# Expert weights stored in memory by chunk, one run of 16 KB per partition and load

**Profiler page.** The page is one execution under the profiler, slowest core; times in us unless marked ns, Lnnn a source line. Parts: engine busy times, 40 slices in busy tenths (PEclk is TensorE's granted clock), DMA queues, the critical chain, the costliest instruction groups (busy, mean ns, idle before and its releaser), DMA issues.

```text
span 1376.8 us, 24840 instructions
## 1 busy us (share of the span) xinstructions
PE 1150.5 (84%) x10036; PEld 585.8 (43%) x10037; DVE 280.3 (20%) x850; ACT 263.5 (19%) x565; POOL 7.1 (1%) x27
## 2 busy tenths in 40 slices
PE   5999999999998877886887787866686778978885
PEld 2776888788863322332332232322232223323232
DVE  2089234420241101111111011010010011011013
ACT  2132135311031211211121121111111112111121
POOL 2000000000000000000000000000000000000000
PEclk8999999999979989998999899988999889999997
DMA  9979322333459899999999999999999999999994
GB/s 367 430 323 368 136 106 78 119 146 136 162 203 367 357 416 412 367 418 417 417 390 418 418 418 418 416 417 419 417 418 418 418 410 417 418 418 418 416 420 171
DMA packets 78267, 475.66 MB, mean 345 GB/s; under 512 B 5980, under 2 KB 7388, under 8 KB 41214
## 3 DMA queue, kind: packets, MB, share of 16 engines
q1 hardware_dynamic: 76256, 472.88, 84.9%
q10 hardware_dynamic: 1982, 2.36, 0.5%
HBM read 473.13 MB, written 2.10 MB: 345 GB/s over the span
## 4 chain that ended last, share of the span: by engine, by line
PE 51%; DMA 27%; SPq 12%; DVE 5%; issue 3%; ACT 2%; DVEq 1%
DMA big<-in_w_down 22%; PE bank L1508 14%; PE bank L1079 14%; SPq L330 11%; PE bank L1542 7%; DMA big<-in_w_gu 4%; PE bank L1255 3%; PE bank L1469 2%; PE bank L1448 2%; PE bank L1433 2%; DMA big<-in_trunk_w 2%; DVE big L762 2%; PE bank L1514 1%; ACT h L411 1%; PE bank L1067 1%
## 5 line engine op out<-in xcount | busy, mean ns | idle before, releaser
L1508 PE MATMUL bank<-big,h 128*32 128x512 f32 x2816 | 363.5, 636 | 75.2 <-DMA big<-in_w_gu 71.8
L1542 PE MATMUL bank<-big,h 128*32 128x256 f32 x2816 | 196.3, 434 | 53.4 <-DMA big<-in_w_down 45.6
L1079 PE MATMUL bank<-h,big 128*128 128x256 f32 x960 | 217.3, 385 | 1.5 <-DVE h L693 1.5
L1508 PEld LDWEIGHTS bank<-big,h 128*32 128x32 f32 x2816 | 78.8, 112 | 278.4 <-issue 173.4
L1079 PEld LDWEIGHTS bank<-h,big 128*128 128x128 f32 x960 | 182.7, 193 | 31.2 <-issue 3.7
L411 ACT ACTIVATE side<-bank 128x256 f32<-128x256 f32 (+1 forms) x140 | 54.7, 392 | 619.9 <-PE bank L1433 385.2
L1542 PEld LDWEIGHTS bank<-big,h 128*32 128x32 f32 x2816 | 97.6, 123 | 139.4 <-DMA big<-in_w_down 48.1
L978 DVE TENSOR_SCALAR side<-iota,work 128x32 f32 (+1 forms) x90 | 17.4, 238 | 460.8 <-issue 460.8
L411 ACT ACT_TABLE_LOAD x68 | 87.2, 1283 | 6.0 <-PE bank L1291 1.7
L1038 DVE TENSOR_SCALAR h<-bank 128x256 f32<-128x256 f32 x44 | 18.7, 425 | 318.3 <-PE bank L1508 318.3
L1439 PE MATMUL bank<-ident,h 128*128 128x128 f32 x88 | 19.8, 308 | 66.7 <-DVE h L1044 66.7
(11 more groups left out here) (233 smaller groups left out, 650.4 us busy)
## 6 DMA issues: line engine op xcount, KB each, us to landing
big<-in_w_gu SPq DMA_DIRECT2D x128, 2048.0 KB, 21.3
big<-in_w_down SPq DMA_DIRECT2D x64, 2048.0 KB, 25.6
big<-in_trunk_w SPq DMA_DIRECT2D x32, 2048.0 KB, 11.2
x<-in_x_t SPq DMA_DIRECT2D x1, 1024.0 KB, 4.9
out_y_t<-x ACTq DMA_DIRECT2D x4, 256.0 KB, 2.1
cinit<-in_c_init_t SPq DMA_DIRECT2D x1, 516.0 KB, 5.8
abias<-in_rpb SPq DMA_DIRECT2D x4, 128.0 KB, 22.6
out_c_new<-abias ACTq DMA_DIRECT2D x1, 512.0 KB
```

What stands on the lines that cost most here:

```text
L1079: ins = pe.matmul(to, w[:, k, b * P:(b + 1) * P], src[:, k, :], start=k == 0, stop=k == KD - 1)
L1508: ins = pe.matmul(up_sum(q), mo["xg"][:, k % 2, k // 2, :], up_weights(expert_slot(e, j), i, q), start=False, stop=k == KD - 1, skip_group ...
L1542: ins = pe.matmul(bank[7][q * SLOTS:(q + 1) * SLOTS, 0:QW], mo["actt"][:, k % 2, k // 2, :], down_weights(expert_slot(e, GU_CHUNKS + j), i ...
```

**Old kernel.**

| what | before |
|---|---|
| time, median of 3 | 1377.32 us (1375.42 to 1381.73) |
| profiled execution, its own time | 1378.55 us |
| its span in the trace | 1376.8 us |
| TensorE matmul busy | 1150.5 us, 84% of the span |
| VectorE, ScalarE busy | 280.3 us, 263.5 us |
| mean granted TensorE clock | 0.931 |
| read from memory | 473.13 MB, 345 GB/s over the span |
| of it expert weights (192 loads of 2048 KB) | 403 MB |

**Computes.**

```
# x: 256 tokens; w_gu: [32, 1024, 2048]; w_down: [32, 1024, 1024]
hgu = xb @ w_gu[e] + b_gu[e]
h_glu, h_lin = jnp.split(hgu, 2, axis=-1)
h_glu = jnp.minimum(h_glu, SWIGLU_LIMIT)
h_lin = jnp.clip(h_lin, -SWIGLU_LIMIT, SWIGLU_LIMIT)
act = (h_lin + 1) * (h_glu * jax.nn.sigmoid(SWIGLU_ALPHA * h_glu))
y = act @ w_down[e] + b_down[e]          # weighted by the gate and added to the token
```

**Change tried.** The host stores the expert weights in another order, in which what a partition takes in one load lies in one piece. The load then reads one run of 16 KB for each partition. The image in SBUF, the slots, the order of the loads, the waits and the matmuls are the same. The host's reordering is no part of the time.

```diff
             def load_expert(e, i, j):
-                k = KD // (GU_CHUNKS if j < GU_CHUNKS else DN_CHUNKS)
-                w, row = (w_gu, j * k * P) if j < GU_CHUNKS else (w_down, (j - GU_CHUNKS) * k * P)
                 slot = expert_slot(i, j)
-                sp.dma_start(expert_ring[:, slot * CHUNK:(slot + 1) * CHUNK].rearrange("p (k n) -> p k n", k=k),
-                             w[bass.ds(e, 1), row:row + k * P, :].rearrange("o (k p) n -> p (o k) n", p=P)
+                w, at = (w_gu, j) if j < GU_CHUNKS else (w_down, j - GU_CHUNKS)
+                sp.dma_start(expert_ring[:, slot * CHUNK:(slot + 1) * CHUNK],
+                             w[bass.ds(e, 1), at, :, :].rearrange("o p n -> (o p) n")
                              ).then_inc(expert_in[i % 2][j], 16)
...
+def _experts(w, chunks):
+    e, k, n = w.shape
+    w = w.reshape(e, chunks, k // (chunks * P), P, n).transpose(0, 1, 3, 2, 4)
+    return w.reshape(e, chunks, P, k * n // (chunks * P))
...
-        "w_gu": a["w_gu"][0],
-        "w_down": a["w_down"][0],
+        "w_gu": _experts(a["w_gu"][0], GU_CHUNKS),
+        "w_down": _experts(a["w_down"][0], DN_CHUNKS),
```

**Outcome.** Run time went down by 1.4%.

| what | before | after |
|---|---|---|
| time, median of 4 runs each | 1377.1 us | 1358.06 us (1356.25 to 1360.89) |
| ratio after / before | | 0.9858, 95% interval 0.9828 to 0.9889 |
| profiled execution, its own time | 1378.55 us | 1356.25 us |
| its span in the trace | 1376.8 us | 1354.5 us |
| mean granted TensorE clock in it | 0.931 | 0.939 |

The account below looks back on a forecast made before the run. From about 480 us on, expert-weight transfers bound the kernel. Raising 417 GB/s to about 426 to 428 gains 2.3% on 730 of 865 us, 17 us: 1377.3 - 17 = about 1361 us, range 1353 to 1372.

Parts of the forecast that it names:

- What bounds it: From about 480 us on, expert-weight transfers bound the kernel: 963 us of transfers against 759 us of passes.
- The new rate: Expert loads go from 417 to about 426 to 428 GB/s, as in the trunk's chunks, gaining 2.1 to 2.6%.
- What of it counts: Between 480 and 1345 us, the gain counts except where transfers wait for a slot: 730 x 2.3% = 17 us.
- 730 of 865 us: Between 480 and 1345 us, the part said to keep the gain once stretches where TensorE holds the ring are left out.
- a net of 17 us: Time saved between 480 and 1345 us: 730 x 2.3% = 17 us.
- TensorE holds the ring: Near 550 to 585, 688 to 723 and 1101 to 1136 us, transfers wait for a slot; the loads' gain is lost.
- Only grows: In slices of 367, 390 and 410 GB/s, the stall where transfers wait for a slot was said only to lengthen.
- The 1361 us: Whole kernel's predicted time: 1377.3 - 17 = about 1361 us, range 1353 to 1372.
- The way to the other side: Expert loads: engines reading 16 KB apart collide in memory; 410 GB/s, 14 us longer, 1391 us; slower by over 0.5%: 0.04.

**Why the prediction was right.**

The main cause of the outcome: the engines that carry the expert weights set the pace, and they spend about 9 ns more for each contiguous piece, whatever its length (4, 8 and 16 KB tried). The change took 2,560 pieces from each engine; the rate rose from 418 to 428 GB/s, and the kernel went from 1377.1 to 1358.06 us, ratio 0.9858 (0.9828 to 0.9889).

- What bounds it. The prediction said: transfers, from 480 us on, as the DMA engines are full while TensorE is not. It held. With more pieces and nothing else changed in the work (each partition's 16 KB stored as four pieces of 4 KB with gaps of 512 B) the kernel took 1392.15 us, 1.25% over the kernel before.
- The new rate. It was read from another stage of the same kernel, where the trunk's loads already had 16 KB per partition: 426 to 428 GB/s. Measured 428. Over the profiled runs of the changed kernel and of four variants of it the trunk's stretch itself read 424 to 428, so the reading was good to about 1%; the gain in rate, forecast at 2.1 to 2.6%, was 2.4%. The comparison was sound: a piece of 16 KB took an engine 614.6 ns in the trunk's stretch before and 614.7 ns in the expert stage after.
- What of it counts. The prediction took 730 of 865 us and a net of 17 us, since the gain is lost where TensorE holds the ring: what a load gained there turns into a longer wait for its slot. The loss is there. Of three slices of 34.4 us with 367, 390 and 410 GB/s, before is short of its 418 by 7.2 us in all; after is short of its 428.5 by 11.0 us in two slices of 33.9 us with 374 and 344. So 3.8 us went there, and 2.4% of 865 us less 3.8 us is 17 us; the lead of after in the traces grows by 17.1 us from 461 us of before to the final norm. That the two agree so closely is luck, for the lead moves by 1 to 2 us with TensorE's clock in single passes. The 730 us were a round allowance: the three slices make 103 us, not 135, and with 762 us the sum gives 17.5 us. "Only grows" missed for one of the three stalls: that near 1101 to 1136 us (410 GB/s) is gone after, where the slice reads 427, and why is open.
- The 1361 us stood 3 us over the measured median. That is within the noise: the gain is 19 us with an interval of 15 to 24, and the sum had 17. The profiled runs differ by 22 us, but 5.1 us of that were there before the loads set the pace. With the same mixer in all six profiled kernels, the first product with expert weights came between 405 and 411 us.
- The way to the other side was that sixteen engines reading 16 KB apart collide in memory. With the runs moved apart, 64 and 32 KB from partition to partition, the kernel took 1354.54 us, ratio 0.9835 (0.9791 to 0.9879), at the same 428 GB/s. The prediction priced that rival at 410 GB/s and 14 us more; its own figures make 15, and a kernel that did run at 410 GB/s, for another cause (quarters of 4 KB), took 1392.15 us.
- What the prediction left open was why longer runs move faster. Two other readings fell. That the order in memory does it: with the changed order but quarters of 4 KB the rate was 410 GB/s, below the 418 of before. That SyncE was held up in handing over the loads, 12% of the chain before and 0% after: its issues did take long where the pieces were many, 393 us in all after 476 us of before, and 56 us in all after. But the engines' share was 1.02 before, and 1.03 with the quarters of 4 KB, where SyncE had 25% of the chain, so these waits left no engine without work and cost nothing in the steady stretches. That they come from a full queue is likely and was not shown.

On why there is a cost by the piece at all, the Trainium skill, page "DMA: Bandwidth & Descriptors", section "Why small descriptors are slow (HBM only)", names a fixed overhead of about 3 cycles for each packet inside the engine, and 32 bytes of descriptor data. At the 850 MHz that the same page of the Trainium skill gives for the fabric (section "Where 436 GB/s comes from"), 3 cycles would be an estimate of 3.5 ns and 9 us for this change; the traces show about 9 ns a piece, at pieces as long as 4 to 16 KB, and decide. What the engine does in the rest of that time no run here shows.

**What to carry to other kernels.**

Where the DMA engines are full, count contiguous pieces as well as bytes: here a piece cost about 9 ns of one engine, 2.9% of an 8 KB piece's 314 ns (8,192 B at a sixteenth of 418 GB/s). Joining two of them saves one such cost, 1.4% of their time, so a layout that halves the count pays even at runs of many KB: 422 GB/s with 8 KB, 428 with 16 KB. Read the rate to be had from a stage of the same kernel whose loads already have the new shape, and then take off the stretches in which another engine holds the buffers, for there a gain in rate is given back. What share of the chain the issuing engine has says little as long as the transfers' share stays at 1.

**What the runs showed that was not expected.**

- The fixed cost is about the same, 9 ns, from 4 KB to 16 KB. Taking the last 8 pieces of an engine off as well, 4.900 - 8 x 0.0088 = 4.83 us per load or 434 GB/s would be the rate without it, an estimate from the 428 GB/s of after and 8.8 ns. The pieces' own times say nearly the same: 8 KB more took 300.6 ns more, which is 436 GB/s over sixteen engines. The Trainium skill, page "DMA: Bandwidth & Descriptors", section "Where 436 GB/s comes from", states a ceiling of 435.2 GB/s for the ports into SBUF; the trace agrees as far as it goes: the most in a slice of the expert stage was 430 GB/s after, and 431 with the runs of 16 KB moved apart. So little is left for still longer runs here: at 8.8 ns, 4 pieces in place of 8 per engine and load would save 35 ns of 4.9 us.
- A faster transfer changed what the chain of waits calls its cause: DMA has 38% of it in place of 27%, and SyncE's queue 0% in place of 12%, though the transfers became shorter.
